# Modulation of the first norm in four groups of two feature tiles, with dense products between the groups

### What does this kernel compute?

```python
def _adaln(cond, w, b):
    return (jax.nn.silu(cond) @ w + b).reshape(cond.shape[0], 3 * N_SUB, D_MODEL)

def _modulate(x, g, mod, j):
    return _rmsnorm(x, g) * (1 + mod[:, 3 * j + 1, None]) + mod[:, 3 * j, None]

def _ffn_half(h, mod, j, g, w1, w3, w2):
    u = _modulate(h, g, mod, j)
    return h + 0.5 * mod[:, 3 * j + 2, None] * ((jax.nn.silu(u @ w1) * (u @ w3)) @ w2)

def reference(x, c, ctx, c_ctx, w_ada, ...):
    for l in range(DEPTH):
        ml = _adaln(c, w_ada[l], b_ada[l])
        mc = _adaln(c_ctx_b, w_ada[l], b_ada[l])
        h = _ffn_half(h, ml, 0, norm_g[l, 0], ffn_w1[l, 0], ffn_w3[l, 0], ffn_w2[l, 0])
        hc = _ffn_half(hc, mc, 0, norm_g[l, 0], ffn_w1[l, 0], ffn_w3[l, 0], ffn_w2[l, 0])
        ...
```

### What was edited?

Each lead group now holds the shift and the scale of two feature tiles (2g and 2g+1) instead of four tiles of shift or of scale, so a group is enough for the norm of its two tiles. The DMA queue takes the first lead group, then the first four weight panels, then the other leads. The leads get other slots: the first weight panels no longer wait for `raw`, and the last four leads wait for the slots of the second group. VectorE and ScalarE go group by group through modulation and norm, and the splits of all four first weight panels are in group 0. TensorE runs dense products of group 0 (4 panels by 2 tiles) ahead of the second lead group's product, and so on; the order of the products of the first four panels goes by pairs of feature tiles up to the last. Six short products keep TensorE busy behind group 0 and three behind group 1, in place of six behind group 3. Later norms add LEADS instead of 1 in their waits on `norm_gain`.

```diff
--- before.py
+++ after.py
@@ -208,8 +208,8 @@
         half_nut = m[:, 1024:3072].rearrange("p (a t) -> p a t", a=8)
         first_nut = m[:, :].rearrange("p (a t) -> p a t", a=KT)
         flat = lambda x: x[:, :, :].rearrange("p d t -> p (d t)")
-        lead_slots = [*(m[:, 1024 * k:1024 * k + 1024] for k in range(4)), *(raw[:, j, :] for j in range(4)), adaw[:, 0, :], adaw[:, 1, :],
-                      flat(lmat), flat(gcr), flat(XTf), s_(2560, 1024), s_(3584, 1024), adaw[:, 0, :]]
+        lead_slots = [*(m[:, 1024 * k:1024 * k + 1024] for k in range(4)), adaw[:, 0, :], adaw[:, 1, :], flat(lmat), flat(gcr),
+                      flat(XTf), s_(2560, 1024), s_(3584, 1024), m[:, 3072:4096], adaw[:, 0, :], adaw[:, 1, :], flat(lmat), flat(gcr)]
         cond = (flat(lmat), flat(gcr))
         product = (flat(XTf), s_(5120, 1024))
 
...
@@ -416,13 +413,11 @@
             sp.dma_start(vec[:, :], vecs_in).then_inc(setup_loaded, 16)
 
             def load(b, j):
-                if isinstance(b, int) and b == 0:
-                    sp.wait_ge(ada_used, 5 + j)
                 sp.dma_start(raw[:, j:j + 1, :], stream[ds(4 * b + j, 1), :, :].rearrange("g p n -> p g n")).then_inc(raw_in[j], 16)
 
             def load_lead(n):
-                if n == 4 * LEADS - 1:
-                    sp.wait_ge(ada_used, 9)
+                if n >= 11:
+                    sp.wait_ge(ada_used, n - 7)
                 sp.dma_start(lead_slots[n], stream[4 * NB + n, :, :]).then_inc(lead_in[n], 16)
 
             def load_ada(q, s):
@@ -431,10 +426,12 @@
                 sp.dma_start(adaw[:, s:s + 1, :], stream[ds(4 * NB + 4 * LEADS + q, 1), :, :].rearrange("g p n -> p g n")).then_inc(ada_in[s], 16)
 
             sp.dma_start(h[:, :, :], h_in.rearrange("(k p) t -> p k t", p=128)).then_inc(h_loaded, 16)
-            for n in range(4 * LEADS):
+            for n in range(4):
                 load_lead(n)
             for j in range(4):
                 load(0, j)
+            for n in range(4, 4 * LEADS):
+                load_lead(n)
             sp.dma_start(cst[:, C_FIRST:NC], consts_in[:, C_FIRST:NC]).then_inc(tables_loaded, 16)
             sp.dma_start(rows[:, :, :].rearrange("p l n -> p (l n)"), rows_in).then_inc(wab_loaded, 16)
 
...
@@ -659,19 +656,22 @@
                     last.then_inc(uh_ready, 1)
                 act.preload_act_table_set("silu_and_others")
 
-            def first_norm():
-
-                split(0, 0)
-                act.wait_ge(norm_gain, 1)
-                for t in range(KT):
+            def first_norm(g):
+
+                if g == 0:
+                    split(0, 0)
+                act.wait_ge(norm_gain, g + 1)
+                for t in (2 * g, 2 * g + 1):
                     act.wait_ge(ut_ready, t + 1)
                     steps.do(act.activation(first_nut[:, t, 0:CTX], first_nut[:, t, 0:CTX], ACT.Identity,
                                             scale=normA[:, t, 0:1], bias=mod[:, t, 0:1]))
                     steps.sync()
                     act.wait_ge(first_aff, t + 1)
                     act.activation(uh[:, t, :], first_nut[:, t, :], ACT.Copy).then_inc(uh_ready, 1)
-                    if t < 3:
+                    if t < 2:
                         split(0, t + 1)
+                if g == 0:
+                    split(0, 3)
 
             def last_residual(B0, G0, n):
 
@@ -1228,13 +1228,14 @@
                 square(0, t)
             ada_evac(0)
             norm_rstd(0)
-            for g in range(1, LEADS):
-                ada_evac(g)
+            for g in range(LEADS):
+                if g:
+                    ada_evac(g)
+                first_norm(g)
             for l in range(DEPTH):
                 if l:
                     half_norm(3 * l, l, 0, *P[("down", l - 1, 1, 2)])
                 else:
-                    first_norm()
                     act.wait_ge(u_ready, KT)
                     load_cond()
                     act.dma_start(wab, wab_in[:, 0:KT * 32]).then_inc(wab_loaded, 16)
@@ -1277,9 +1278,10 @@
             def ada_mod(g):
 
                 have(dve, ada_turned, g + 1)
-                bias = vec[:, V_ADA + 4 * g:V_ADA + 4 * g + 4].rearrange("p (a b) -> p a b", b=1).broadcast_to([128, 4, 2])
-                dve.tensor_tensor(mod[:, 4 * g:4 * g + 4, :], bank[5][:, 0:8].rearrange("p (a b) -> p a b", b=2), bias,
-                                  ALU.add).then_inc(mod_sums, 1)
+                tiles = slice(2 * g, 2 * g + 2)
+                bias = vec[:, V_ADA:V_ADA + 16].rearrange("p (s a b) -> p s a b", s=2, b=1)[:, :, tiles, :].broadcast_to([128, 2, 2, 2])
+                dve.tensor_tensor(mod[:, 0:16, :].rearrange("p (s a) k -> p s a k", s=2)[:, :, tiles, :],
+                                  bank[5][:, 0:8].rearrange("p (s a b) -> p s a b", s=2, b=2), bias, ALU.add).then_inc(mod_sums, 1)
 
             def modulation(q, s):
 
...
@@ -1362,7 +1364,7 @@
                 c0 = norm_conds(n)
                 if j is not None:
                     gain(l, j)
-                    dve.wait_ge(norm_gain, n + 1)
+                    dve.wait_ge(norm_gain, n + LEADS)
                 dve.wait_ge(rstd_ready, n + extra(n) + 1)
 
                 def low(t):
@@ -1398,33 +1400,35 @@
                     wait(dve, sq_added, t - 1)
                     dve.tensor_tensor(nacc, nacc, nsq[:, t % 2, :], ALU.add).then_inc(sq_added, 1)
 
-            def first_scaled():
-
-                dve.wait_ge(rstd_ready, 1)
-                for t in range(KT):
+            def first_scaled(g):
+
+                if g == 0:
+                    dve.wait_ge(rstd_ready, 1)
+                for t in (2 * g, 2 * g + 1):
                     dve.tensor_tensor(first_nut[:, t, :], h[:, t, :], nrs, ALU.mult).then_inc(ut_ready, 1)
 
-            def first_norm():
-
-                g = vec[:, V_NG:V_NG + 8].rearrange("p (a b) -> p a b", b=1).broadcast_to([128, KT, 2])
-                have(dve, mod_sums, LEADS)
-                stt(out=normA[:, :, :], in0=mod[:, 8:16, :], scalar=1.0, in1=g, op0=ALU.add, op1=ALU.mult).then_inc(norm_gain, 1)
-                dve.wait_ge(norm_gain, 1)
-                dve.wait_ge(ut_ready, KT)
-
-                def affine(t):
+            def first_norm(g):
+
+                tiles = slice(2 * g, 2 * g + 2)
+                ng = vec[:, V_NG + 2 * g:V_NG + 2 * g + 2].rearrange("p (a b) -> p a b", b=1).broadcast_to([128, 2, 2])
+                have(dve, mod_sums, g + 1)
+                stt(out=normA[:, tiles, :], in0=mod[:, 8 + 2 * g:10 + 2 * g, :], scalar=1.0, in1=ng,
+                    op0=ALU.add, op1=ALU.mult).then_inc(norm_gain, 1)
+                dve.wait_ge(norm_gain, g + 1)
+                dve.wait_ge(ut_ready, 2 * g + 2)
+                for t in (2 * g, 2 * g + 1):
                     dve.tensor_scalar(first_nut[:, t, CTX:T], first_nut[:, t, CTX:T], normA[:, t, 1:2], mod[:, t, 1:2],
                                       ALU.mult, ALU.add).then_inc(first_aff, 1)
-
-                affine(0)
-                affine(1)
-                for t in range(KT):
-                    if t < 4:
+                for t in (2 * g, 2 * g + 1):
+                    if g == 0:
                         split(0, t)
                     dve.wait_ge(uh_ready, t + 1)
                     dve.tensor_tensor(ul[:, t, :], first_nut[:, t, :], uh[:, t, :].bitcast(f32), ALU.subtract).then_inc(u_ready, 1)
-                    if t + 2 < KT:
-                        affine(t + 2)
+                if g == 0:
+                    split(0, 2)
+                    split(0, 3)
+                if g + 1 < LEADS:
+                    first_scaled(g + 1)
 
             def residual_halves(B, j, t, n):
 
@@ -2011,16 +2015,13 @@
                     have(dve, pair_done[1], G0 + 2)
 
             first_sums()
-            ada_mod(0)
-            ada_mod(1)
-            first_scaled()
-            for g in range(2, LEADS):
+            first_scaled(0)
+            for g in range(LEADS):
                 ada_mod(g)
+                first_norm(g)
             for l in range(DEPTH):
                 if l:
                     half_norm(3 * l, l, 0, *P[("down", l - 1, 1, 2)])
-                else:
-                    first_norm()
                 ffn(l, 0)
                 half_norm(3 * l + 1, l, 1, *P[("down", l, 0, 2)])
                 heads(l)
@@ -2189,7 +2190,6 @@
                     def step(i, first):
                         B, G = B0 + i, G0 + i
                         if first and n == 0:
-                            first_panels(B, G, (0,) * 4, 0, list(OPENING) + FIRST[1] + FIRST[2] + FIRST[3])
                             return
                         if first and halved(n):
                             half_panels(B, G, n, 0, HALF_FIRST[:3])
@@ -2703,10 +2703,27 @@
             sums_but_last(0)
             sum_last(0)
             ada_turn(0)
-            for g in range(1, LEADS):
-                ada_first(g)
-                ada_turn(g)
-            keep_busy(6, 6)
```

(27 more changed lines are left out.)

### What does the profiler show before the change?

One profiled execution on the slowest core, in us unless ns is written; L12 is line 12 of the kernel. 1 busy time (PEld: TensorE's weight loads), 2 busy tenths in 40 slices (PEclk: granted clock), 3 DMA queues, 4 the chain that ended last, 5 costly groups with the idle time before them and its releaser, 6 DMA issues.

```text
span 3045.5 us, 50158 instructions
## 1 busy us (share of the span) xinstructions
PE 2970.5 (98%) x17660; PEld 2460.2 (81%) x17660; DVE 1975.2 (65%) x3534; ACT 1436.2 (47%) x2383; POOL 300.8 (10%) x236
## 2 busy tenths in 40 slices
PE   7999999999999999999999999999999999999998
PEld 5888887777887678888888888888778779699887
DVE  4777767767534744445665766757777776766767
ACT  4222357676545732224222242223677766644654
POOL 0000013334100000001000000001133320000000
PEclk9999999999999999999999999999999999999999
DMA  7545421111122022232544534434221114145554
GB/s 280 190 169 176 169 71 62 62 49 61 49 97 70 29 90 97 97 104 95 183 148 156 179 119 164 167 140 166 67 69 62 55 63 153 56 160 177 163 185 152
DMA packets 101844, 365.62 MB, mean 120 GB/s; under 512 B 11216, under 2 KB 12880, under 8 KB 101584
## 3 DMA queue, kind: packets, MB, share of 16 engines
q1 hardware_dynamic: 98384, 353.02, 33.9%
q10 hardware_dynamic: 3328, 10.81, 1.1%
HBM read 362.67 MB, written 1.11 MB: 119 GB/s over the span
## 4 chain that ended last, share of the span: by engine, by line
PE 88%; DVE 4%; ACT 4%; issue 3%; DMA 1%; SPq 0%; POOL 0%; DVEq 0%; ACTq 0%; POOLq 0%
PE bank L2076 67%; PE bank L2055 4%; PE bank L2057 2%; PE bank L2412 1%; PE bank L2629 1%; PE bank L2602 1%; PE bank L2376 1%; ACT ada_raw L918 1%; PE bank L2615 1%; PE bank L2347 1%; PE bank L2423 1%; PE bank L2435 1%; PE bank L2402 1%; ACT whi L567 1%; PE bank L2433 1%
## 5 line engine op out<-in xcount | busy, mean ns | idle before, releaser
L2076 PE MATMUL bank<-uh,whi 128*128 128x512 f32 (+1 forms) x2688 | 1015.9, 378 | 11.1 <-DVE wlo L1270 2.9
L567 ACT ACTIVATE whi<-raw 128x1024 fp32r<-128x1024 f32 x520 | 548.9, 1058 | 994.7 <-PE bank L2076 967.2
L2076 PE MATMUL bank<-uh,wlo 128*128 128x512 f32 (+1 forms) x2688 | 974.9, 363 | 0.7 <-issue 0.2
L2076 PE MATMUL bank<-ul,whi 128*128 128x512 f32 (+1 forms) x2688 | 974.7, 363 | 0.0
L1270 DVE TENSOR_TENSOR wlo<-raw,whi 128x1024 fp32r<-128x1024 f32 x492 | 613.0, 1247 | 369.8 <-ACT whi L567 360.4
L2076 PEld LDWEIGHTS bank<-uh,whi 128*128 128x128 f32 x2688 | 508.4, 189 | 104.2 <-issue 31.5
L2076 PEld LDWEIGHTS bank<-uh,wlo 128*128 128x128 f32 x2688 | 507.7, 189 | 79.1 <-issue 8.0
L2076 PEld LDWEIGHTS bank<-ul,whi 128*128 128x128 f32 x2688 | 508.9, 189 | 68.4 <-issue 6.3
L2076 PE MATMUL bank<-bh,whi 128*128 128x512 f32 (+1 forms) x930 | 340.1, 366 | 0.8 <-DVE bl L1993 0.8
L2076 PE MATMUL bank<-bl,whi 128*128 128x512 f32 (+1 forms) x930 | 337.6, 363 | 0.0
L2076 PE MATMUL bank<-bh,wlo 128*128 128x512 f32 (+1 forms) x930 | 337.6, 363 | 0.0
(11 more groups left out here) (320 smaller groups left out, 3813.2 us busy)
## 6 DMA issues: line engine op xcount, KB each, us to landing
raw<-stream SPq DMA_DIRECT2D x524, 512.0 KB, 3.3
ada_raw<-stream SPq DMA_DIRECT2D x131, 512.0 KB, 4.3
gc_row<-gc_rows ACTq DMA_DIRECT2D x16, 512.0 KB, 3.6
h<-h_in SPq DMA_DIRECT2D x1, 2048.0 KB, 10.6
m<-stream SPq DMA_DIRECT2D x4, 512.0 KB, 12.4
cst<-consts SPq DMA_DIRECT2D x1, 1104.0 KB, 13.4
scr<-stream SPq DMA_DIRECT2D x2, 512.0 KB, 16.3
lmat<-cond ACTq DMA_DIRECT2D x2, 512.0 KB, 4.1
```

The lines of the kernel that those rows point to most:

```text
L567: act.activation(whi[:, j, :], raw[:, j, :], ACT.Copy).then_inc(hi_ready, 1)
L2076: last = mm(bank[j if to is None else to][:, c0:c1], w(t, a), x[:, t, c0:c1], start=n == 0, stop=n == 3 * kts - 1)
```

### How fast was the old version?

| | before |
|---|---|
| time, median of 3 runs | 3046.14 us (3045.98 to 3047.29) |
| the profiled execution: its own time, its span | 3047.39 us, 3045.5 us |
| PE (TensorE) busy | 2970.5 us (98%) |
| DVE (VectorE) busy | 1975.2 us (65%) |
| ACT (ScalarE) busy | 1436.2 us (47%) |
| POOL (GpSimd) busy | 300.8 us (10%) |
| chain of work that ended last, by engine | PE 88%, DVE 4%, ACT 4%, issue 3%, DMA 1% |
| mean granted TensorE clock | 0.997 of full speed |

### What was expected?

TensorE was taken to set the end. An earlier start of 10.8 us against 6.8 of lead work and turns and 7.4 of waits, less 0.9 of old gaps, gave +2.5, the clock about +1: 3049.6 us, range 3044.0 to 3055.0.

### Did it help?

Change in run time: +0.16%.

The changed kernel takes 3051.11 us (median of 20 runs, 3049.39 to 3053.60) beside 3045.99 us before (20 runs): 5.1 us slower, ratio 1.0016, 95% interval 1.001 to 1.0022. The profiled execution has a span of 3049.9 us, 4.4 us longer than that of before.

What follows compares the result with a forecast made beforehand.

Steps and rivals of the forecast that it cites:

- The earlier start: First dense product, before at 37.8 us: group 0 alone lets the norm begin, product at about 27.0, 10.8 us earlier.
- Lead products among the dense products: TensorE's opening: lead products of groups 1 to 3, before under the transfers, now cost three times 1.9 us.
- turns: TensorE's opening: two turns of about 0.5 us now stand among dense products, part of 6.8 us given back.
- The stretch between groups 0 and 1: TensorE: group 1's lead product, 1.9 us, then about 3.6 us of waiting until its first dense product.
- A feature tile's three dense products: TensorE's dense products hardly stop once running, 46 matmuls in 10 us; a feature tile's three take 0.68 us.
- Other waits for the norm's tiles: TensorE waits 1.2 us in group 0 for VectorE, about 2.6 us more for tiles of groups 1 to 3.
- A fall of TensorE's clock behind the first pause: Pauses around group 0 may bring the lower clock back under dense products, about +1 us in the mean.
- the way to a clear loss: Clock stays lower through seven tiles behind the first pause: 4.8 us more, at 3054 us; slower given 0.22.
- Everything after the opening is unchanged: The program behind the opening was claimed to stay as before, with no term in the sum.
- The sum of the opening: Opening on TensorE: -10.8 + 6.8 + 7.4 - 0.9 = +2.5 us, before about +1 for the clock.

### Why was the prediction right, and where its terms were off?

The forecast was a small loss: 3049.6 us in a range of 3044 to 3055, from an earlier start that is paid for by work and waits on TensorE. Measured are 3051.1 us, 5.1 more than before, 0.16%. The direction and the mechanism were right, and the time lies in the range. That it came as near as 1.5 us is in part luck: the opening lost some 3 us more than its sum, and the rest of the program gave back 1.5 us that nobody had forecast.

The main cause: the change makes no dense work shorter; it moves the first dense product from 37.8 to 28.1 us, and in exchange puts lead work, which had run under the transfers, and the norm's chain into TensorE's stream. Between the first dense product and the second block of panels TensorE loses 17.0 us instead of 0.9. The largest single piece is one stretch of 5.6 us between the dense products of groups 0 and 1, where lead product, eviction, turn, modulation, norm and low half follow one another and nothing else is left for TensorE. With TensorE's program alone changed (the lead product of group 1 ahead of group 0's dense products, its turn in their middle, and the three short products behind it left out), that chain ran beside them and the kernel took 3045.4 us, ratio to the kernel before 0.9998 (0.9989 to 1.0007). That run also kept TensorE's clock up. With only the pause ahead of the dense products filled by short products, which keeps the clock up and leaves the chain, the kernel took 3049.1. The granted clock read 1.00 from 28 to 34 us in both, so the 3.7 us between them are the chain's, the larger part; in the traces the stretch lost 4.55 us and the clock's fall had cost 1.45.

Point by point:

- The earlier start, forecast at 10.8 us, was 9.7. The chain on VectorE and ScalarE was sized rightly, but it began later: the last sum of squares for the norm, which stands ahead of it, took 1.91 us of TensorE in this execution and 1.02 before. In two variants where it took 1.02 again the first product stood at 27.1 and 27.4 us, by the forecast of 27.0.
- Lead products among the dense products, forecast at 1.9 us each, took 1.95 and 1.96, turns 0.37 and 0.36 instead of 0.5. The stretch between groups 0 and 1, forecast as 1.9 + 3.6 us, was 5.61. A feature tile's three dense products take the 0.68 us forecast, though the count it was read from (46 in 10 us) would give 0.65: three starts 0.227 us apart are 0.68.
- Other waits for the norm's tiles, forecast at 1.2 us in group 0 and 2.6 in groups 1 to 3, were 0.88 and 2.13.
- A fall of TensorE's clock behind the first pause was forecast at +1 us in the mean; the way to a clear loss was that it lasts for seven feature tiles of three products, 4.8 us. It lasted for seven single products, at 0.43 instead of 0.23 us, 1.45 us. With the pause filled the granted clock stayed at 1.00 and the kernel was 2.0 us faster in the median, with intervals that overlap; later stretches, where the clock was also higher in that run's profile, can have part in it.
- The step that failed: "Everything after the opening is unchanged". The panels of the second block of weights stand in the DMA queue behind two modulation panels that wait for the last lead product. That product now runs after 53 us instead of by 33.6, so the panels are issued at 57.1 instead of 37.2, and TensorE waits 1.16 us at the second block. With those transfers put ahead 0.62 us of pause were left, and the time, 3050.9, could not be told from the change's; so the late transfer makes about half of the pause.
- A term left out: after each break the first dense product holds the next back by 0.08 to 0.12 us more, 1.14 us in the sum against 0.28 before.

The sum of the opening was thus too small by some 3 us (2.5 + 1 forecast, 6.7 in the trace). What the rest of the program gave back (the last matmul stands 5.1 us later) stays open.

Putting all lead products ahead of all dense ones again, with groups and transfers as changed, did not give the old time back: that kernel took 3051.5 us. Its dense products ran without a pause, but began at 43.0 us. The first eviction that they waited for came 2.1 us late, behind ScalarE's splits of weight panels, and behind that wait TensorE's granted clock stood at 0.50, so that the last two lead products took 3.6 and 3.3 us instead of 1.9. So the groups' chains cost time ahead of the dense products too; what they would cost there at the full clock was not tried. A chain costs little where dense products that are ready cover it, and behind group 0 in the changed kernel nothing covered it.

On the clock, the Trainium skill ("TensorE: Matmul & The Clock Gate", section "What's actually happening") says that the throttled state is the default and that activity releases it. The runs fit this: with the pause filled by lead work or short products the granted clock read 1.00 from 28 to 34 us; with it left open, in the changed kernel, 0.72 in the mean and 0.50, the lower of its two levels (1.2 of 2.4 GHz), from 30 to 32 us.

### What carries over to other kernels?

When a stage is cut into groups so that a bound engine can begin earlier, count what each group puts into that engine's stream, and ask of each group's chain which ready work covers it: the next group's first step belongs ahead of the ready work, not behind it. An earlier start is worth only what is left after that. And look at what waits on the last group in the in-order queues: here two transfers that waited for it held back four others that did not, though putting the four ahead took only 0.5 us out of a pause and did not show in the time.

### What did the runs show of the hardware?

In these profiles the granted clock says nothing before its first record, though it reads 1.00 there. That record stands at 19.6 us in the kernel before and at 22.6 us in the changed one. From 19 to 23 us both read 1.00, yet the same two passes of the second sum of squares (L2124 before, L2125 after) took 1.02 us in one and 1.91 in the other, from the timelines of before and after:

```profile
19.94 1.02 PE L2124 MATMUL bank<-scr,cst 128*128 128x512 f32 x2
```

```profile
20.55 1.91 PE L2125 MATMUL bank<-scr,cst 128*128 128x512 f32 x2
```

TensorE's code ahead of them is the same. In the four variants they took 1.91, 1.69, 1.02 and 1.02 us, with the first record at 23.2, 22.3, 20.4 and 20.3 us. So the moment at which the clock first rises differed by over 3 us among six executions with the same code up to there, and about 1 us of an opening can't be compared between single profiles.
